# Feed-forward weights of the second layer cast from f32 on every load, with no bf16 copy kept

## What was changed

For tiles of the second layer, gate, up and down units are never stored, so all four tiles load them from f32 with the cast. The units of `w_in` and `w_out` are decided ahead of the new test: they are stored on the layer's first tile and read back, as before. Per core the second layer has 22 + 22 gate and up units and 24 down pieces, 68 in all. Before, the copies served 40 x 3 + 28 x 2 = 176 loads of this layer.

```diff
 def wants_store(g, kind, i, *piece):
     t = g % NTILE
     if kind in ("in", "out"):
         return t == 0
+    if g >= NTILE:
+        return False
     first = kind in ("gate", "up") and i % 9 < 8
     return t == (0 if first else 1)
```

## What the kernel has to compute

```python
for l in range(DEPTH):            # DEPTH = 2
    h = rmsnorm(x, norm_mix_pre[l])
    ...                           # h @ w_in[l], four mixers, concatenated
    x = x + rmsnorm(mix, norm_mix_post[l])
    h = rmsnorm(x, norm_ffn_pre[l])
    ff = (jax.nn.silu(h @ w_gate[l]) * (h @ w_up[l])) @ w_down[l]
    x = x + rmsnorm(ff, norm_ffn_post[l])
```

## Where the time went without the edit

| | |
|---|---|
| median of the timed runs | 1731.25 us (lowest 1729.68) |
| the profiled execution | 1734.8 us, its span 1733.3 us |
| TensorE matmul busy | 1613.4 us, 93% |
| weight and store queue (q0) | 246.67 MB, 61.2% of 16 engines' span |
| HBM read / written by the core | 282.48 MB / 70.97 MB |
| loads from the bf16 copy (256 KB) | 488, 3.8 us to landing |
| stores of the copy (256 KB) | 176, 7.7 us |
| loads of gate or up from f32 | 48 each, 7.8 us |

### One profiled run, no edit

The page is one execution under the profiler, slowest core; times in us unless marked ns, Lnnn a source line. Parts: engine busy times, 40 slices in busy tenths (PEclk is TensorE's granted clock), DMA queues, the critical chain, the costliest instruction groups (busy, mean ns, idle before and its releaser), DMA issues.

```text
span 1733.3 us, 37928 instructions; the slowest of 8 cores (1723.0 to 1733.3 us)
## 1 busy us (share of the span) xinstructions
PE 1613.4 (93%) x14064; PEld 1300.8 (75%) x14064; DVE 839.3 (48%) x1790; ACT 756.5 (44%) x1180; POOL 518.5 (30%) x966
## 2 busy tenths in 40 slices
PE   5666999999999999999999889999999999999995
PEld 3434877888778887888878668688887888778884
DVE  5546535346444555354563545534555355535312
ACT  2455345432655335543455325463355543554111
POOL 2411443223234221223413333222332422222220
PEclk9957999999999999999999999999999999999998
DMA  9934998886769856459948999767666975535542
GB/s 211 250 73 105 203 212 196 119 223 184 166 146 215 243 144 161 116 168 230 232 116 187 220 224 223 141 118 206 197 168 140 217 245 140 154 112 149 180 128 99
DMA packets 128563, 301.69 MB, mean 174 GB/s; under 512 B 23424, under 2 KB 36864, under 8 KB 128384
## 3 DMA queue, kind: packets, MB, share of 16 engines
q0 software_dynamic: 92192, 246.67, 61.2%
q1 hardware_dynamic: 36192, 52.60, 9.8%
HBM read 282.48 MB, written 70.97 MB: 204 GB/s over the span
## 4 chain that ended last, share of the span: by engine, by line
PE 79%; DMA 6%; ACT 4%; SPq 4%; DVE 4%; issue 2%; POOL 0%; DVEq 0%; ACTq 0%; POOLq 0%
PE pf L94 50%; PE pm L94 28%; SPq L130 4%; ACT L100 2%; DMA XB<-x 2%; DMA WR<-w_in_u 2%; DVE FFR L103 1%; DMA UDX<-FFR 1%; DVE NTMP L111 1%; ACT TMPF L100 1%; ACT RSTM L100 1%; DMA WR<-w_down_u 1%; DMA XB<-xT 1%; ACT FFR L100 0%; DMA wb<-WR 0%
## 5 line engine op out<-in xcount | busy, mean ns | idle before, releaser
L94 PE MATMUL pf<-HF,WR 128*128 128x272 bf16 x5632 | 686.3, 282 | 19.0 <-ACT TMPF L100 7.5
L94 PEld LDWEIGHTS pf<-HF,WR 128*128 128x128 bf16 x5632 | 550.5, 99 | 136.0 <-issue 30.5
L130 POOL DMA_DIRECT2D WR<-wb x520 | 279.0, 538 | 746.0 <-PE pf L94 451.7
L94 PE MATMUL pf<-ACTB,WR 128*128 128x272 bf16 x2816 | 335.5, 280 | 0.8 <-DMA WR<-w_down_u 0.8
L94 PEld LDWEIGHTS pf<-ACTB,WR 128*128 128x128 bf16 x2816 | 275.1, 98 | 53.5 <-issue 2.3
L94 PE MATMUL pm<-H,WR 128*128 128x272 bf16 x2240 | 272.6, 280 | 17.7 <-DMA WR<-w_in_u 13.0
L103 DVE TENSOR_TENSOR ACTB<-pf,TMPF 128x544 bf16<-128x544 f32 x176 | 127.2, 723 | 319.6 <-PE pf L94 206.7
L94 PEld LDWEIGHTS pm<-H,WR 128*128 128x128 bf16 x2240 | 218.3, 98 | 64.2 <-issue 23.7
L100 ACT ACTIVATE TMPF<-pf 128x544 f32<-128x544 f32 x176 | 109.9, 624 | 304.0 <-PE pf L94 276.4
L100 ACT ACT_TABLE_LOAD x123 | 157.8, 1283 | 84.0 <-PE pm L94 50.8
L100 ACT ACTIVATE MR<-pm 128x544 f32<-128x544 f32 (+4 forms) x184 | 95.0, 526 | 187.4 <-PE pm L94 187.2
(11 more groups left out here) (122 smaller groups left out, 1311.0 us busy)
## 6 DMA issues: line engine op xcount, KB each, us to landing
WR<-wb POOLq DMA_DIRECT2D x488, 256.0 KB, 3.8
wb<-WR POOLq DMA_DIRECT2D x176, 256.0 KB, 7.7
WR<-w_down_u POOLq DMA_DIRECT2D x64, 256.0 KB, 6.0
WR<-w_gate_u POOLq DMA_DIRECT2D x48, 256.0 KB, 7.8
WR<-w_up_u POOLq DMA_DIRECT2D x48, 256.0 KB, 7.8
WR<-w_in_u POOLq DMA_DIRECT2D x40, 256.0 KB, 10.3
XB<-xT SPq DMA_DIRECT2D x32, 272.0 KB, 9.7
x<-FFR SPq DMA_DIRECT2D x32, 272.0 KB, 12.9
```

What stands on the lines that cost most here:

```text
L94: return Ins(self.h and self.h.matmul(out, lhsT=lhsT, rhs=rhs, start=start, stop=stop))
L130: return Ins(self.h and self.h.dma_start(out=out, in_=in_))
```

## Measured

About level: a run takes 0.44% more time than it did.

The changed kernel takes 1739.71 us (median) against 1730.47 us of the kernel before in the same comparison: ratio 1.0044, 95% interval 1.003 to 1.0059. It is slower by about half a per cent, inside the range of the forecast and on the other side of no change.

What follows compares the result with a forecast made beforehand. The prediction took TensorE to bound the kernel from the first feed-forward stage on. It summed 1731 - 10 + 3 = 1724 us, with a range of 1711 to 1744.

Steps and rivals of the forecast that it cites:

- Stores beside tile 4's f32 loads: Tile 4's feed-forward, about 970 to 1030 us: dropping 40 stores gives back 8 us of waits and 2 of clock.
- 8 of the 11.4 us of weight waits: Tile 4's feed-forward: of TensorE's waits for w_up_u and w_gate_u, 7.0 + 4.4 us, 8 us were expected back.
- 3 us of new waits at the starts of the stages, beside the x traffic: Tiles 5 to 7, stage starts: the f32 loads were put at 3 us of new waits, added to the forecast time.
- down pieces cast and stored at full TensorE pace: Tile 5's down pieces before, 1340 to 1380 us: loaded in f32 and stored, with TensorE busy 20.00 of 20 us.
- The last stage as the tightest: Last stage, a unit used every 1.8 us: the weight queue's share may rise from 49.0% to 0.8 or 0.9.
- nine slots cover a landing of 6 to 8 us: Last stage: nine slots were said to cover a load that takes 6 to 8 us to land.
- The other side, 10 us for each of three tiles: Tiles 5 to 7: doubled f32 load cost saturates the last stage, waits at each start; about 1751 us, or 1770 if DMA-bound throughout.

## Looking back

### Why the prediction was right on the gain and wrong on the price

**The main cause.** The kernel came out slower (1739.71 against 1730.47 us, ratio 1.0044) because casting the second layer's early gate and up weights from f32 makes the next tile's x, which the mixer needs, land late at the start of the stages in which TensorE runs the feed-forward of tiles 5 and 6. Over 35 us at the start of tile 5's stage (core 2) the median landing of an x load went from 9.2 to 20.9 us; ScalarE waited for x to square it; the silu of a gate stood behind; TensorE waited for that silu, 4.4 us in tile 5's stage and 5.3 in tile 6's on the mean of the 8 cores where it had been 0.9 in each. These two stages grew by 6.5 and 6.7 us on the mean core, which ate the 11.6 us that the dropped stores gave back in tile 4's stage. With no stores and bf16 copies (the first layer's) loaded for all of tiles 5 to 7, the kernel took 1722.27 us; with only gate and up units 0 to 9 of these tiles cast from f32, which are loaded while x is landing, it took 1735.68; with only the other 48 of a tile's 68 units cast, which the program loads once x has landed, 1723.05.

**Stores beside tile 4's f32 loads: right in size, in part by luck.** The forecast was 10 us back, 8 of waits and 2 of clock. Tile 4's stage went from 219.7 to 208.1 us, and to 206.2 with the stores dropped and bf16 loads for tiles 5 to 7. With the loads cast but every store kept it stayed at 217.7 and the kernel took 1751.83. The sign and the size hold; the timed runs put the gain of the whole kernel without stores, with bf16 loads, at 0.43%. The forecast took 8 of the 11.4 us of weight waits without giving a reason for the 8. On the mean of the 8 cores TensorE's waits in this stage did shrink by 8.1 us, but as 11.1 us of weight waits and some 4 us of others that went, and 7.0 us of new waits for a late silu, which the forecast did not have. Busy time fell by 3.5 us, at a granted clock of 0.984 for 0.974.

**"3 us of new waits at the starts of the stages, beside the x traffic": the step that failed.** The place was right, the term was mis-sized: it measured 13.2 us on the mean core of the two profiled executions. The term was put down without a working, and the sum had the x traffic as something beside which weights come late. It was the other way round: TensorE's new weight waits are 0.6 us in tile 5's stage of the slowest core, and it is x that is delayed by the weights: the last of the eight x loads lands 42.2 us after the start of that stage, 33.7 before (mean of the 8 cores). The evidence used, down pieces cast and stored at full TensorE pace with the DMA engines 0.97 and 0.89 busy, came from a part of a stage in which no x is loaded, so it could only show that weights arrive in time. With the x loads of tiles 5 to 7 cut to 32 of 544 columns, and all f32 loads in place, cores 4 to 7 had stages of 199.4, 203.6 and 200.5 us where the changed kernel had 207.8, 208.7 and 204.5.

**The last stage as the tightest: wrong.** The forecast took its doubled share as the danger. The share did double, 49.0% to 99.2% on the weight queue, and a load took 9.3 us to land instead of 2.9. The stage took 124.6 us in both kernels on the mean core. The forecast had nine slots cover a landing of 6 to 8 us; by its own pace of one unit per 1.8 us they cover about 16, an estimate that 9.3 lies within. No x is loaded in this stage.

**The other side, 10 us for each of three tiles: half right.** Its premise was an f32 load that costs the engines twice a bf16 one, and the doubled share in the last stage bears that out. Waits came at the starts of two of the three stages, which grew by 6.5 and 6.7 us and not by 10, and they were for silus behind a late x and only in small part for weights; the saturated last stage lost nothing.

**Slowest core and mean core.** The mean of the 8 cores is 1724.3 us over 15 runs of the kernel before (timed beside the experiments) and 1727.9 over four of the changed kernel; the slowest core's span goes from 1729.2 to 1737.2. So 3.5 of the 8 us are on the mean core, and the rest is that the slowest core has moved from 4.9 to 9.3 us above the mean. The profiled execution of before had a mean of 1729.3, high among these, so its tile 4 stage may overstate the stores' cost: over nine runs without stores and with bf16 loads the mean is 1715.4 us, which puts the stores' share at 8.9 us and that of the f32 loads at 12.4. What spreads the cores goes with the late x: the slowest is 8.4 us above the mean with the early units cast, 5.3 with the late ones and 5.2 with none; why the cores then differ is not shown.

### What to carry to other kernels

A load that arrives in time on its own queue can still cost time through what it delays on another: before making a stream wider, list what else lands in the same stretch and who waits for it, in order, on every engine. A transfer's price can be set by where it stands in the stage more than by its bytes; here 20 cast units of each of three tiles cost 13 us of the kernel's time and the other 48 under 1. When a store is dropped and loads grow, judge the two stage by stage, since each may sit in its own.

### What was not expected of the hardware

In the last stage the weight queue showed 99.2% of the 16 engines' time, with loads landing in 9.3 us, and TensorE lost nothing: the stage took 124.6 us, as it did at 49.0%. Here the busy share did not say that the stream was late.

At the start of tile 5's stage the x queue and the weight queue shared full engines at 44.6% and 54.7% (core 2 of the changed kernel), and the x load's landing rose from 9.2 to 20.9 us although its queue moved the same 4.72 MB in the 35 us. The Trainium skill, "DMA: Bandwidth & Descriptors", section "Queues, rings and completion order", says that each DMA engine takes turns between its queues packet by packet. That neither queue is shut out agrees with turns being taken; the order of packets was not looked at, so no run here shows it.

Cores 0 and 1, 2 and 3, 4 and 5, 6 and 7 drift apart in pairs when the early units are cast: over the runs compared the two of a pair differ by 12.4 us on average in the changed kernel and by 11.1 with the early units alone, while any two cores of different pairs differ by 8.1 and 7.5. Before it is 4.0 in a pair and 4.1 otherwise, and with the late units cast 5.3 and 4.6. With all of these units cast but every store kept it is 6.0 and 6.0 over three runs, so casting the early units is not enough to bring it about. With the early units alone the faster of a pair takes 1720.1 us on the mean and the slower 1731.2, where with no f32 loads in tiles 5 to 7 they take 1712.6 and 1718.2: both lose, and not alike. The Trainium skill, "HBM Reference", section "Specifications (TRN2)", says that the two cores of a pair share one HBM domain's bandwidth. The pairing in the two kernels agrees with that; no run here takes one core of a pair away, so whether HBM is what sets the two apart stays open.
